# Own storage for pieces behind boundaries, opening chunks in narrow matmuls, squares summed eight pieces later, layer norm's steps back to back

**Profile.** The page is one execution under the profiler, slowest core; times in us unless marked ns, Lnnn a source line. Parts: engine busy times, 40 slices in busy tenths (PEclk is TensorE's granted clock), DMA queues, the critical chain, the costliest instruction groups (busy, mean ns, idle before and its releaser), DMA issues. The chain is left out here.

```text
span 2582.2 us, 38647 instructions
## 1 busy us (share of the span) xinstructions
PE 2508.3 (97%) x15268; PEld 2229.8 (86%) x15268; DVE 1784.5 (69%) x2243; ACT 1279.0 (50%) x1612; POOL 95.1 (4%) x71
## 2 busy tenths in 40 slices
PE   7999989999999999889999999999899999999997
PEld 7999978888888888778888888889788888888886
DVE  7997488765776577697787766664775565665655
ACT  5444565544554455555555444444544444444443
POOL 2000110000000000110000000001100000000002
PEclk9999999999999999999999999999999999999998
DMA  8564545555555555445455555655455555555552
GB/s 266 165 195 147 180 147 184 190 186 189 179 195 180 195 187 188 147 140 170 154 172 168 176 180 185 189 180 195 131 196 189 186 183 191 181 190 182 187 188 82
DMA packets 304381, 459.24 MB, mean 178 GB/s; under 512 B 11392, under 2 KB 152960, under 8 KB 304256
## 3 DMA queue, kind: packets, MB, share of 16 engines
q1 hardware_dynamic: 304112, 457.39, 54.5%
q10 hardware_dynamic: 144, 0.13, 0.0%
HBM read 455.39 MB, written 2.10 MB: 177 GB/s over the span
## 5 line engine op out<-in xcount | busy, mean ns | idle before, releaser
L1509 DVE TENSOR_TENSOR w_lo<-raw,w_hi 128x1024 fp32r<-128x1024 f32 x862 | 1056.2, 1228 | 743.0 <-ACT w_hi L981 742.0
L981 ACT ACTIVATE w_hi<-raw 128x1024 fp32r<-128x1024 f32 x862 | 909.5, 1058 | 1017.1 <-PE ps L621 843.9
L619 PE MATMUL ps<-h_split,w_hi 128*128 128x512 f32 x3840 | 1363.0, 399 | 29.7 <-DVE h_split L1512 25.6
L621 PE MATMUL ps<-h_split,w_lo 128*128 128x256 f32 x3840 | 1078.9, 281 | 0.0
L619 PEld LDWEIGHTS ps<-h_split,w_hi 128*128 128x128 f32 x3840 | 723.9, 189 | 209.2 <-issue 17.3
L621 PEld LDWEIGHTS ps<-h_split,w_lo 128*128 128x128 f32 x3840 | 728.3, 190 | 0.2
L619 PE MATMUL ps<-act_split,w_hi 128*128 128x512 f32 x1872 | 661.4, 398 | 2.7 <-DVE scaled L1509 2.6
L621 PE MATMUL ps<-act_split,w_lo 128*128 128x256 f32 x1872 | 526.1, 281 | 0.0
L619 PEld LDWEIGHTS ps<-act_split,w_hi 128*128 128x128 f32 x1872 | 352.3, 188 | 89.5 <-DVE scaled L1509 2.9
L621 PEld LDWEIGHTS ps<-act_split,w_lo 128*128 128x128 f32 x1872 | 354.3, 189 | 0.0
L628 PE MATMUL ps<-h_split,w_hi 128*128 128x256 f32 x544 | 155.7, 286 | 13.3 <-DVE w_lo L1509 13.3
(11 more groups left out here) (237 smaller groups left out, 1825.8 us busy)
## 6 DMA issues: line engine op xcount, KB each, us to landing
raw<-w_up SPq DMA_DIRECT2D x152, 1024.0 KB, 5.1
raw<-w_in SPq DMA_DIRECT2D x114, 1024.0 KB, 5.3
raw<-w_down SPq DMA_DIRECT2D x108, 1024.0 KB, 5.0
raw<-w_out SPq DMA_DIRECT2D x32, 1024.0 KB, 5.0
raw<-w_in SPq DMA_DIRECT2D x18, 512.0 KB, 5.9
raw<-w_branch_m SPq DMA_DIRECT2D x8, 1024.0 KB, 5.4
raw<-w_branch_a SPq DMA_DIRECT2D x8, 1024.0 KB, 5.5
x<-xT SPq DMA_DIRECT2D x4, 512.0 KB, 9.5
```

Source lines behind the costliest of these rows:

```text
L619: nc.tensor.matmul(ps[:, bank, :], w_hi[:, slot, cols], rhs[:, k, :], start=(k == 0), stop=False)
L621: last = nc.tensor.matmul(ps[:, bank, T:2 * T], w_lo[:, slot, cols], rhs[:, k, 0:T], start=False, stop=(k == pieces * kn - 1))
L981: nc.scalar.activation(w_hi[:, n.slot(SPLIT_SLOTS), :], raw[:, slot, half:half + 1024], ACT.Copy).then_inc(hi_ready, 1)
L1509: return nc.vector.tensor_tensor(out, a, b, op)
```

**Timings so far.**

| what | us |
|---|---|
| median of 3 runs | 2588.61 (2587.88 to 2590.64) |
| the profiled execution, its own time | 2583.99 |
| its span | 2582.2 |
| PE busy | 2508.3 (97%) |
| DVE busy | 1784.5 (69%) |
| ACT busy | 1279.0 (50%) |
| POOL busy | 95.1 (4%) |

**Task.**

```python
def first_block(x, ...):
    h = rms_norm(x, norm_mix_pre)
    u = h @ w_in                                   # 2048 x 4352
    y_a = short_gated_conv_mixer(u_a, conv_a_w)
    y_b = silu(layer_norm(causal_depthwise_conv(glu(u_b), conv_b_w) + conv_b_bias, ln_b_gain, ln_b_bias))
    y_c = multiscale_pool_mixer(u_c, pool_w, pool_scale)
    y = concatenate([y_a, y_b, y_c]) @ w_out       # 2048 x 2048
    x = x + rms_norm(y, norm_mix_post)             # boundary 1
    h = rms_norm(x, norm_ffn_pre)
    f = conv_gated_mlp(h, w_up, conv_w, conv_b, w_down)   # 2048 x 11264, 5632 x 2048
    return x + rms_norm(f, norm_ffn_post)          # boundary 2, to the second block

def second_block(x, ...):
    proj = rmsnorm(x, norm_mix_pre) @ w_in         # mLSTM heads, block attention, gates
    y = (g_m * (mlstm @ w_branch_m) + g_a * (attention @ w_branch_a)) @ w_out
    x = x + rmsnorm(y, norm_mix_post)              # boundary 3
    f = relu(rmsnorm(x, norm_ffn_pre) @ w_up) ** 2 @ w_down
    return x + rmsnorm(f, norm_ffn_post)
```

**Patch.**

- Pieces 0 and 1 behind each boundary get storage of their own (`early_hi`, `early_lo`), so five pieces instead of three or four are split before the boundary and three instead of four inside its loop.
- The chunk that opens a product is computed by three 256-column matmuls (`opening_piece`), which start on the high half of a tile before its low half is there; its result is taken in one DVE multiplication (`take_opened`).
- The new norm's squares keep six buffers, two of the eight are taken after the boundary's loop, and DVE adds them in the second chunk (`add_squares`), where POOL added them during the boundary. PE sums them two pieces into the second chunk (eight pieces in for the second block's first norm).
- The closing chunk's last two tiles lie in banks of their own, and their squares are taken tile by tile.
- The layer norm's mean is summed two pieces earlier, its tables are loaded ahead, and its scaling, silu and splits are done in three stages, grouped.

```diff
+        early_at = (C + KT * T * 4, ACT_SPLIT + KT * T * 4)
+        early_hi = [place(f"early_hi{i}", [128, 2, 1024], f32r, at=at) for i, at in enumerate(early_at)]
+        early_lo = [place(f"early_lo{i}", [128, 2, 1024], f32r, at=at + 8192) for i, at in enumerate(early_at)]
...
-        BOUNDARY_SPLITS = {3: 4, 4: 5, 5: 6, 6: 7}
+        BOUNDARY_SPLITS = {3: 5, 5: 6, 6: 7}
...
-        CENTER, SQUARE, VAR_FOLD, VAR_SUM, VAR_ROOT, VAR_SCALE, LN_TANH, LN_SILU, LN_HI, LN_LO = (
-            TAP_END[2] + d for d in (3, 3, 4, 5, 5, 5, 5, 6, 6, 7))
+        MEAN_SUM, CENTER, SQUARE, VAR_SUM, VAR_FOLD, VAR_ROOT, VAR_SCALE = (
+            TAP_END[2] + d for d in (0, 2, 2, 2, 3, 3, 4))
...
+        def freed_by(n):
+            if not n.terms:
+                for first in (M1, W2, M2):
+                    if first <= n.base < first + 2:
+                        return None
+                    if first + 2 <= n.base < first + 6:
+                        return n.base - 6
+            return n.plus(-4)
...
+        SQUARE_HOME = [squares[:, 0, :, :], squares[:, 1, :, :], gate_pair[:, 0, :, :], gate_pair[:, 1, :, :],
+                       scaled[:, 0, :, :], scaled[:, 1, :, :], squares[:, 0, :, :], squares[:, 1, :, :]]
...
+            def opening_piece(n, p, kn, banks, norm):
+                (hi, lo), across = split_home(n), 2 * len(banks)
+                pe.wait_ge(lo_ready, n.value(LO_CREDIT + 1))
+                for kk in range(kn):
+                    k = p * kn + kk
+                    tiles = [(slice((kk * across + t) * 128, (kk * across + t + 1) * 128),
+                              ps[:, banks[t // 2], T * (t % 2):T * (t % 2) + T], t % 2) for t in range(across)]
+                    pe.wait_ge(norm_hi, 16 * PRE[norm] + k + 1)
+                    for cols, out, odd in tiles:
+                        nc.tensor.matmul(out, hi[:, cols], h_split[:, k, 0:T], start=(k == 0 and not odd), stop=False)
+                        nc.tensor.matmul(out, lo[:, cols], h_split[:, k, 0:T], start=False, stop=False)
+                    pe.wait_ge(h_ready, 16 * PRE[norm] + k + 1)
+                    for cols, out, odd in tiles:
+                        last = nc.tensor.matmul(out, hi[:, cols], h_split[:, k, T:2 * T], start=False,
+                                                stop=(k == 15 and odd == 1))
+                last.then_inc(piece_used, 1)
...
+            def second_chunk(norm, n, q):
+                pe.wait_ge(pair_combined, q.value(PAIR_CREDIT - 2))
+                for p in range(8):
+                    if p == 2:
+                        sum_norm(norm)
+                    piece(n.plus(p), p, 2, range(4, 8), h_split, 8)
...
-            wide_chunk(Step(M1), Step(qup1[0]), 0, h_split, need=h_need(N_PREF1))
-            chunk_after_sum(N_PREF1, Step(M1 + 8), Step(qup1[0] + 2), 4, h_split)
+            opening_chunk(N_PREF1, Step(M1))
+            second_chunk(N_PREF1, Step(M1 + 8), Step(qup1[0] + 2))
+            opened_by(N_PREF1)
...
             def post_and_pre(post, pre, gain, next_piece):
-                split(Step(next_piece + 3))
                 take_root(post, D)
                 for q in range(8):
                     if q in BOUNDARY_SPLITS:
                         split(Step(next_piece + BOUNDARY_SPLITS[q]))
                     high_pair(pre, gain, q, x_ready, 16 * POST[post] + 2 * q + 1)
-                    square(pre, q, x_ready, 16 * POST[post] + 2 * q + 2, x[:, 2 * q:2 * q + 2, :])
+                    if q < 6:
+                        square_pre(pre, q)
...
             for norm in SUMMED:
-                sum_squares(norm)
+                if norm == N_PRE1 or norm in POST:
+                    sum_squares(norm)
...
+            def add_squares(norm, *pairs):
+                for q in pairs:
+                    dve.wait_ge(squares_ready, 8 * SUMMED[norm] + q + 1)
+                    if q > 1:
+                        dve.wait_ge(squares_added, ADDED_BEFORE[norm] + q - 1)
+                    tt(square_sum[:, :, :], square_sum[:, :, :] if q > 1 else SQUARE_HOME[0], SQUARE_HOME[q], ALU.add
+                       ).then_inc(squares_added, 1)
...
+            def take_opened(norm, r, out):
+                dve.wait_ge(piece_used, {N_PREF1: M1 + 7, N_PRE2: W2 + 6 + r, N_PREF2: M2 + 7}[norm] + USED_CREDIT + 1)
+                tt(out, tiles_of(r), bcast(pre_scale[:, :]), ALU.mult).then_inc(opened, 1)
...
             def layer_norm(n):
...
                 elif n == VAR_SCALE:
                     make_scale(N_LN)
-                for j in range(3):
-                    pair = conv_b[:, 2 * j:2 * j + 2, :]
-                    if n == VAR_SCALE + j:
+                    for j in range(3):
                         dve.wait_ge(ln_squared, j + 1)
-                        tt(pair, pair, bcast(scale[:, :]), ALU.mult).then_inc(ln_scaled, 1)
...
+                        tt(pair(j), pair(j), bcast(scale[:, :]), ALU.mult).then_inc(ln_scaled, 1)
+                elif n == VAR_SCALE + 1:
+                    silu(0)
+                    silu(1)
+                elif n == VAR_SCALE + 2:
+                    silu(2)
+                    low_b(0)
+                elif n == VAR_SCALE + 3:
+                    low_b(1)
+                    low_b(2)
```

More of the change, by code:

```diff
@@ L418, in build, with split_home @@
         qW2 = at - 2
-        qG2 = qW2 + 2
-        qY2 = qW2 + 29
-        qM2 = qY2 + 8 * 4
+        qG2 = qW2
+        qY2 = qW2 + 27
+        qM2 = qY2 + 8 * 4 - 2
+        def split_home(n):
+            for first, early in ((M2, 3), (W2, 2), (M1, 1)):
+                if n.base >= first:
+                    if not n.terms and n.base < first + 2:
+                        i = int(first == M2)
+                        return early_hi[i][:, n.base - first, :], early_lo[i][:, n.base - first, :]
+                    slot = (n.base - 2 * early) % SPLIT_SLOTS
+                    return w_hi[:, slot, :], w_lo[:, slot, :]
+            slot = n.base % SPLIT_SLOTS
+            return w_hi[:, slot, :], w_lo[:, slot, :]
+        def freed_by(n):
[6 more added lines that the diff above has]
+            return n.plus(-4)
         def piece2(n):
@@ new lines, in closing_tiles, with closing_piece @@
+            def closing_tiles(norm, hi, lo, kk, tiles, rhs, k, end):
+                for t in tiles:
+                    cols = slice((kk * 4 + t) * 128, (kk * 4 + t + 1) * 128)
+                    last = whole_tile(hi, lo, cols, closing_tile(norm, t), rhs, k, k == 0 and t != 1, k == end and t != 0)
+                return last
+            def closing_piece(norm, n, p, rhs, end):
+                hi, lo = split_home(n)
+                pe.wait_ge(lo_ready, n.value(LO_CREDIT + 1))
+                for kk in range(2):
+                    last = closing_tiles(norm, hi, lo, kk, range(4), rhs, 2 * p + kk, end)
+                last.then_inc(piece_used, 1)
@@ L652, in last_piece @@
+            def last_piece(norm, n, p, rhs):
+                hi, lo = split_home(n)
                 pe.wait_ge(lo_ready, n.value(LO_CREDIT + 1))
@@ L654, in last_piece @@
                     for kk in range(2):
-                        cols = slice((kk * 4 + t) * 128, (kk * 4 + t + 1) * 128)
-                        last = whole_tile(slot, cols, banks[t // 2], t, rhs, 2 * p + kk, 2 * p + 1)
-                    if t == 1:
+                        last = closing_tiles(norm, hi, lo, kk, (t,), rhs, 2 * p + kk, 2 * p + 1)
+                    if t in (1, 2):
                         last.then_inc(half_summed, 1)
[L659 to L674, removed]
                 last.then_inc(piece_used, 1)
@@ L711, in closing_chunk @@
                 nc.tensor.matmul(total, ones, square_sum[:, 0, :], start=True, stop=False)
[L712 to L717, removed]
+                last_piece(norm, n.plus(pieces - 1), pieces - 1, rhs)
@@ new lines, in closing_chunk @@
+                pe.wait_ge(squares_ready, 8 * SUMMED[norm] + 7)
+                for t in range(2):
+                    nc.tensor.matmul(total, ones, squares[:, 0, t, :], start=False, stop=False)
+                pe.wait_ge(closing_squared, POST[norm] + 1)
+                nc.tensor.matmul(total, ones, squares[:, 1, 0, :], start=False, stop=False)
+                pe.wait_ge(squares_ready, 8 * SUMMED[norm] + 8)
+                nc.tensor.matmul(total, ones, squares[:, 1, 1, :], start=False, stop=True).then_inc(stat_summed, 1)
@@ L730, in first_two @@
-            def first_two(first, need, norm):
-                for n, (c, p) in enumerate(FIRST_TWO):
[L733 to L738, removed]
+                for p in range(8):
+                    if p == 2:
+                        sum_norm(norm)
+                    piece(n.plus(p), p, 2, range(4, 8), h_split, 8)
@@ L740, in _, with opened_by, first_two @@
+            def opened_by(norm):
+                pe.wait_ge(opened, 2 * PRE[norm])
+                pe.wait_ge(mean_ready, PRE[norm])
+            def first_two(first, norm):
```

(70 more changed lines are left out.)

266 lines of the change are left out of this document (155 added, 111 removed).

**Predicted.** TensorE, 97% busy, was taken as the bound, so only gaps and lower-clock stretches could be won. Layer norm 8 us plus boundaries 18 us made 26 us, to 2562.6; 1 us taken back gave 2563.5 us, range 2552 to 2577.

**Effect.** Run time went down by 0.73%.

The kernel with the change takes 2563.6 us (median of 7 runs, 2560.1 to 2574.08) against 2588.21 us before (median of 7, 2575.21 to 2590.64): a ratio of 0.9927, with a 95% interval of 0.9904 to 0.995. The same kernel run a second time beside the kernel before gave 2564.18 us (8 runs) against 2580.47 us (29 runs), 0.9932 [0.9905, 0.996]. Over both sets the means are 2582.0 us before (36 runs) and 2564.6 after (15), 17.4 us apart (95% interval 14 to 21). The profiled execution of after took 2574.08 us, the slowest of its seven, beside 2583.99 us of before.

The account below looks back on a forecast made before the run.

Parts of the forecast that it names:

- The main cause: DVE's loop at the boundaries: POOL's adding squares slows an addition into x to 1.60 us; without it DVE gains 6 to 8 us.
- 6 us a boundary, 18 in all: At the three boundaries: 6 us won at each, 18 us in all, of some 11 us winnable at each.
- what DVE takes up later: Second chunk behind a boundary: DVE's eight additions of squares, 5 us, fit under the chunk's 22.6 us on PE.
- One us had been taken back: Second chunks of the boundaries: 1 us deducted from the summed gain because they become tighter.
- its way to the slower side: Each boundary: DVE, carrying squares, splits second-chunk pieces late, PE waits some 5 us; 2595 us; chance of slower 0.07.
- The storage of its own: DVE's loop at a boundary: one split of 1.2 us less, within the 6 to 8 us DVE gains.
- The layer norm: At the layer norm: of 13.5 us missing, fewer and larger stages win about 8 us.
- 5 to 6: At the layer norm: waiting in us that fewer and larger stages still leave, with three pieces in store.
- The start on the high half: Opening chunk at a boundary: starting products on a tile's high half gives 0.7 us more.
- The shorter closing: Closing at a boundary: being shorter, it gives 0.3 us more.
- The narrow matmuls cost nothing: Opening chunk: three narrow matmuls also take 0.35 us, so they add no time.
- One reading of the rows: Third boundary before the change: last tile's products begin at 1855.97, end near 1857.4; sum of squares follows at 1859.0.

**Why the time was met and the sum was not.**

The forecast was 2563.5 us, and 2563.6 and 2564.18 us were measured. But the sum that led to it, 26 us less than before, was too large: the means of all runs are 17.4 us apart, and at equal pace of TensorE the traces show some 13 to 17 us, 13 to 14 in the two traces of the kernel as it was changed.

- **The main cause** of the gain was named rightly: POOL's additions of squares ran beside DVE's loop at the boundaries and slowed it. With them gone from the loop, DVE's addition into x takes 0.69 us instead of 1.60, and its loop at boundary 3 takes 24.3 us instead of 30.9, one split of 1.2 us less among it. PE's opening chunk, the first 64 tile products behind the boundary, takes 25.0 us instead of 30.3. With POOL's additions alone put back (and DVE's taken out) the opening chunk took 29.0 us, and the stages of boundaries 1 and 3 (each from one closing to the next) lost 2.2 and 2.4 us of the 5.2 and 3.7 that the change wins there. For the loop 6 to 8 us were forecast, and 6.6 it was.
- **"6 us a boundary, 18 in all"** was right for the opening chunks and wrong for the stages. The opening chunks end 6.4, 6.9 and 6.4 us sooner behind the closing. What is left at equal pace is 5.2 us at boundary 1, 3.7 at boundary 3 and 0.1 to 3.0 at boundary 2, some 9 to 12 us together. Boundary 3's stage also holds, some 370 us behind the closing, a wait of PE of 0.6 us that before does not have; it costs 0.9 us, and its cause is not known.
- **The step that failed in it** is that what DVE takes up later would fit under the second chunk, the next 64 products. At boundary 3 the second chunk takes 25.1 us instead of 23.2, as PE waits three times for DVE's additions and splits (0.30, 0.40 and 0.43 us); with the additions on POOL it has no wait. One us had been taken back for all three boundaries, and one boundary alone cost 1.8.
- **Boundary 2** loses its gain of 6.9 us almost whole by PE's 160th product: PE waits 4.40 us for DVE to take the second opened product, 1.62 for a split and 0.77 for a gate row, 6.8 us against 3.9 of waits for splits before. The squares are not the reason, as the same three waits were 6.4 us with the additions on POOL. Giving the second product a buffer of its own turned them into 7.4 us of waits for splits; putting off DVE's scale and settling of x by eight pieces cut them to 4.5 us, and the stretch from the closing to the first head's values from 80.3 to 77.9. So it is DVE's load and order there, about a third of it this side work. The forecast gave no price to the new norm's sum, which the change takes later here, eight pieces into the second chunk: the first opened product can be taken 50.1 us behind the closing mark, where it was 44.8, although the chunk itself is done 6.9 us sooner. That this is the rest of the loss is read from the rows; no run moved the sum forward. The forecast had waits of 5 us in the second chunk as its way to the slower side, for another reason (splits that the squares delay) and at each boundary.
- **The storage of its own** was counted as gain alone, one split less in the loop. At boundary 2 its splits stand on DVE ahead of the closing additions, and PE waits 2.28 us for the squares there instead of 1.15.
- **The layer norm** was given 8 us and brought 3.4 to 4.8. The idle time left over was sized well, 2.25 + 3.69 = 5.9 us against "5 to 6". Left out was the slower clock behind it: from 255 to 265 us PE is busy throughout, at a granted clock of 0.70, and issues 61 matmuls where 86 fit, 2.9 us. The 13.5 us before held such a share too, and it does not go away with part of the waiting. With the layer norm's steps of before put back the stretch up to the first closing took 319.0 instead of 315.1 to 315.3 us.
- **The start on the high half**, 0.7 us a boundary, came 0.65 us sooner on PE's first product and was worth 0 to 0.5 us in the stage. With the start on both halves put back the second chunk ended at the same time within 0.05 us, because DVE sets its end, and the stages of boundaries 1 and 3 took 760.1 and 734.7 us against 760.2 and 734.2. The shorter closing, for which 0.3 us were forecast, is the other 0.4 us by which the first product comes sooner (8.4 to 7.4 us behind the closing mark).
- **"The narrow matmuls cost nothing"** is nearly so: three of 256 columns take 0.3600 us where the pair takes 0.3533, 0.4 us for a chunk's 64 products. Three that took 0.35, as the forecast says, ran at the quicker of two paces.
- **One reading of the rows was off.** The products that begin at 1855.97 in before were taken for the last tile's, ending near 1857.4 with the sum of squares at 1859.0. They are the last two tiles', they end at 1858.86, and the sum follows at once. The sum of the forecast does not use it.
- **Why the time came out right all the same** is luck: two errors cancelled. The gain was put at 25 us where the means show 17.4, and it was taken from 2588.6 us, the median of three runs, where the mean of 36 is 2582.0. The runs spread at least in part because TensorE runs long stretches at 0.3467 or at 0.3533 us a product: 680 us at the quicker pace, as in one run, are 13 us. The kernel before lay between 2570 and 2593 us in 29 runs, after between 2557 and 2573 in 8. That the pace accounts for the spread is argued from the profiled executions; the others have no trace. Whether the change makes the quicker pace likelier stays open.

**What to carry to other kernels.**

Before work is moved from an engine that disturbs a loop to one that is in the loop, count the receiving engine's work in each stretch that it lands in: here the move ended each opening chunk more than 6 us sooner, and the chunk behind it gave 1.8 us back at once. Then follow the gain to the next place where the engines meet, one boundary at a time: at the boundary where the new norm's scale came later, the 6.9 us won were gone some 100 products on. Where a wait is shortened, price the clock behind it on its own, since the matmuls missing while PE is busy don't come back with the idle time. Where runs of one kernel spread by more than the terms of a change, take the baseline from many runs, and compare stages between marks that both traces have, at the same pace.

**What the runs showed of the hardware that was not expected.**

At a granted clock of 1.00, with PE 60.00 us busy in 60 us, 341 or 348 matmuls are issued, and a product of 512 and 256 columns takes 0.3533 or 0.3467 us. A pace holds for anything from some 15 us to over 1000 (in the run with the layer norm's steps put back the slower one from 1491 to 2525 us) and was seen to change only at a short pause of PE: in after at 791.87 us, where PE pauses about 0.3 us for nothing that the profile names, from 0.347 to 0.353, and at 525.28, where one product starts 0.06 us late, the other way. At boundary 3 PE's first matmuls of the second chunk start 2.47/7 = 0.353 us apart (1846.80 to 1849.27), and behind a 0.30-us wait for a split 1.74/5 = 0.348 (1850.54 to 1852.28). Several traces change at the same places of the program and in different directions. What picks the pace was not found.

DVE's addition of two 128 x 512 tiles in SBUF takes 0.69 us alone and 1.60 to 1.61 us beside an addition of POOL, in before and in the run with POOL's additions put back. Its split of a 128 x 256 tile, which reads two tiles as well, took 1.5 us beside one in before (1855.74 to 1857.26), and 0.48 alone.
